# Square roots that read the sums directly, and attention's transposes one step further behind the logits

### What is the reference?

```python
def rms_norm(x, gain=None):
    xf = x.astype(jnp.float32)
    y = xf * lax.rsqrt(jnp.mean(xf * xf, axis=-1, keepdims=True) + RMS_EPS)
...
def l2_norm(x):
    xf = x.astype(jnp.float32)
    return xf * lax.rsqrt(jnp.sum(xf * xf, axis=-1, keepdims=True) + RMS_EPS)
...
def dsa_mixer(h, w_in, kv_norm, w_uk, w_uv, w_out):
...
        p = jax.nn.softmax(logits, axis=-1).astype(h.dtype)
        o_lat = jnp.einsum('bqhk,bqkr->bqhr', p, c_sel)
...
def gated_deltanet_mixer(h, w_in, conv_w, a_log, dt_bias, out_norm, w_out):
...
    q = jnp.repeat(l2_norm(q.reshape(b, t, B_K_HEADS, B_HEAD_DIM)), rep, axis=2)
    k = jnp.repeat(l2_norm(k.reshape(b, t, B_K_HEADS, B_HEAD_DIM)), rep, axis=2)
...
    o = rms_norm(o, out_norm) * jax.nn.silu(z)
```

### What does the change do?

A tile `eps` of 128x1 holds epsilon. The square roots read their sums (from the bank, or from `ssq`) with the mean's factor as scale and `eps` as bias, and free the bank themselves; VectorE's scaling passes and its `var_ready` signals are gone, and VectorE waits for the root by the bank's free semaphore. In the heads of the DeltaNet layer one root over both tiles becomes two, one for each bank. In attention the distance between logits and transposes is LAG = 3 instead of 2.

```diff
--- before.py
+++ after.py
@@ -28,6 +28,7 @@
 NARROW = 32
 SEL = min(256, T // 4)
 PAIR_STEPS = HEADS // 2 * TT
+LAG = 3
 HALF = T // 2
 HALVES = 6 * D // HALF
 C_Q, C_KV, C_QI, C_KI = 0, HEADS * HD, HEADS * HD + RANK, HEADS * HD + RANK + IH * ID
@@ -147,6 +148,7 @@
         ident = sb("ident", [P, P])
         stacked = sb("stacked", [P, NARROW])
         ones = sb("ones", [P, P])
+        eps = sb("eps", [P, 1])
         fnorm = sb("fnorm", [P, KD])
         kvn = sb("kvn", [P, 2])
         w_ring = sb("w_ring", [P, 2, KD, P])
@@ -609,16 +611,16 @@
                     if last == KD:
                         mm.then_inc(psum_full[s], 1)
 
-                for m in range(PAIR_STEPS + 3):
+                for m in range(PAIR_STEPS + LAG + 1):
                     if m < PAIR_STEPS:
                         logits(m)
-                    if m == PAIR_STEPS + 1:
+                    if m == PAIR_STEPS + LAG - 1:
                         mark("attn_out")
                         out_tile(0, 0, KD - 2)
-                    if 2 <= m < PAIR_STEPS + 2:
-                        turn_probs(m - 2)
-                    if m >= TT + 2 and (m - 2) % TT == 0:
-                        outputs((m - 2) // TT - 1)
+                    if LAG <= m < PAIR_STEPS + LAG:
+                        turn_probs(m - LAG)
+                    if m >= TT + LAG and (m - LAG) % TT == 0:
+                        outputs((m - LAG) // TT - 1)
                     if 0 < m < HALVES:
                         half_columns(m - 1)
                     if m < HALVES:
@@ -1327,6 +1329,7 @@
         @block.gpsimd
         def _(pool):
             nc.gpsimd.memset(cond[:, :, :], 0.0).then_inc(sem("cond_zero"), 1)
+            nc.gpsimd.memset(eps[:, :], EPS).then_inc(sem("cond_zero"), 1)
             nc.gpsimd.memset(ones[:, :], 1.0).then_inc(sem("consts"), 1)
             nc.gpsimd.memset(ident[:, :], 0.0).then_inc(sem("pool_zeroed"), 1)
             pool.wait_ge(sem("pool_zeroed"), 1)
@@ -1541,8 +1544,9 @@
                     if x_block:
                         act.wait_ge(*x_block(k))
                     nc.scalar.activation(hT[:, k, :], xT[:, k, :], ACT.Square).then_inc(sem("squares"), 1)
-                act.wait_ge(sem("var_ready"), t.turn("var") + 1)
-                nc.scalar.activation(rstd[:, :], rstd[:, :], ACT.Sqrt).then_inc(sem("std_ready"), 1)
+                full(2)
+                nc.scalar.activation(rstd[:, :], bank[2][:, :], ACT.Sqrt, scale=1.0 / D, bias=eps[:, 0:1]
+                                     ).then_inc(psum_free[2], 1)
                 if stage == "norm0":
                     modulations()
                 high = prelude() if prelude else None
@@ -1589,9 +1593,9 @@
                 act.wait_ge(sem("idx_ready"), 1)
                 act.sem_inc(psum_free[0], 1)
                 in_high(4)
-                act.wait_ge(sem("var_ready"), t.turn("var") + 1)
-                nc.scalar.activation(rstd[:, :], rstd[:, :], ACT.Sqrt).then_inc(sem("std_ready"), 1)
-                t.turn(2)
+                full(2)
+                nc.scalar.activation(rstd[:, :], bank[2][:, :], ACT.Sqrt, scale=1.0 / RANK, bias=eps[:, 0:1]
+                                     ).then_inc(psum_free[2], 1)
                 evac(1, relu[:, 0, :])
                 full(1)
                 nc.scalar.activation(widx[:, :, :], bank[1][:, 0:TT * IH].rearrange("p (t h) -> p t h", h=IH), ACT.Copy,
@@ -1655,13 +1659,13 @@
                         act.wait_ge(psum_full[s], marks["attn_out"][s] + m // 2)
                     nc.scalar.activation(aw[:, s, 0, :, :], w_ring[:, s, :, :], ACT.Copy).then_inc(sem(f"high_done{s}"), 1)
 
-                for m in range(PAIR_STEPS + 3):
+                for m in range(PAIR_STEPS + LAG + 1):
                     if m < PAIR_STEPS:
                         exponentials(m)
-                    if 2 <= m < PAIR_STEPS + 2:
-                        turned(m - 2)
-                    if m >= TT + 2 and (m - 2) % TT == 0:
-                        hp = (m - 2) // TT - 1
+                    if LAG <= m < PAIR_STEPS + LAG:
+                        turned(m - LAG)
+                    if m >= TT + LAG and (m - LAG) % TT == 0:
+                        hp = (m - LAG) // TT - 1
                         full(6)
                         nc.scalar.activation(o_hi[:, hp, :], bank[6][:, :], ACT.Copy).then_inc(sem("ao_high"), 1)
                     if m < HALVES:
@@ -1840,8 +1844,10 @@
                         ins.then_inc(sem("v_silu"), 1)
 
                 def roots(i):
-                    act.wait_ge(sem("var_ready"), t.turn("var", 2) + 2)
-                    nc.scalar.activation(rn[:, :, :], rn[:, :, :], ACT.Sqrt).then_inc(sem("std_ready"), 1)
+                    for q, per in ((0, 3), (1, 2)):
+                        act.wait_ge(psum_full[5 + q], marks["gdn_heads"].get(5 + q, 0) + per * i + 1)
+                        nc.scalar.activation(rn[:, q, :], bank[5 + q][:, :], ACT.Sqrt, bias=eps[:, 0:1]
+                                             ).then_inc(psum_free[5 + q], 1)
 
                 def exponentials(i, a):
 
@@ -1923,8 +1929,9 @@
                     ins.then_inc(sem("o_squares"), 1)
 
                 def deviations(n):
-                    act.wait_ge(sem("var_ready"), t.turn("var") + 1)
-                    nc.scalar.activation(ssq[:, n % 2, :], ssq[:, n % 2, :], ACT.Sqrt).then_inc(sem("std_ready"), 1)
+                    act.wait_ge(sem("o_squares"), n + 1)
+                    nc.scalar.activation(ssq[:, n % 2, :], ssq[:, n % 2, :], ACT.Sqrt, scale=1.0 / BD, bias=eps[:, 0:1]
+                                         ).then_inc(sem("std_ready"), 1)
 
                 for s in range(SOLVES):
                     for m in range(2):
@@ -1970,7 +1977,7 @@
                     weight_high(m, 1)
 
             act.wait_ge(sem("x_loaded"), 32)
-            act.wait_ge(sem("cond_zero"), 1)
+            act.wait_ge(sem("cond_zero"), 2)
             nc.scalar.activation(cond[:, :, 0:1], c_in[:, :].unsqueeze(2), ACT.Silu).then_inc(sem("cond_ready"), 1)
             norm("norm0", l=0, sh=SH_M, sc=SC_M, split=hxa)
             attention()
@@ -2023,12 +2030,7 @@
 
             def norm(stage, nth=None, to=None, between=None):
                 sync(stage)
-                full(2)
-                nc.vector.tensor_scalar(rstd[:, :], bank[2][:, :], 1.0 / D, EPS, ALU.mult, ALU.add
-                                        ).then_inc(sem("var_ready"), 1)
-                dve.wait_ge(sem("var_ready"), t.turn("var") + 1)
-                dve.sem_inc(psum_free[2], 1)
-                dve.wait_ge(sem("std_ready"), t.turn("std") + 1)
+                dve.wait_ge(psum_free[2], t.turn(2) + 1)
                 step(nc.vector.reciprocal(rstd[:, :], rstd[:, :]))
 
                 def low_of_input(k):
@@ -2049,12 +2051,7 @@
 
             def attention():
                 sync("attn")
-                full(2)
-                nc.vector.tensor_scalar(rstd[:, :], bank[2][:, :], 1.0 / RANK, EPS, ALU.mult, ALU.add
-                                        ).then_inc(sem("var_ready"), 1)
-                dve.wait_ge(sem("var_ready"), t.turn("var") + 1)
-                dve.sem_inc(psum_free[2], 1)
-                dve.wait_ge(sem("std_ready"), t.turn("std") + 1)
+                dve.wait_ge(psum_free[2], t.turn(2) + 1)
                 step(nc.vector.reciprocal(rstd[:, :], rstd[:, :]))
                 dve.wait_ge(sem("small_loaded"), 48)
                 for r in range(2):
@@ -2133,8 +2130,8 @@
                         maxima(m)
                     if m >= 1:
                         normalise(m - 1)
-                    if m >= TT + 3 and (m - 3) % TT == 0:
-                        output_low((m - 3) // TT - 1)
+                    if m >= TT + LAG + 1 and (m - LAG - 1) % TT == 0:
+                        output_low((m - LAG - 1) // TT - 1)
                 output_low(KD - 1)
                 dve.wait_ge(sem("halves_turned"), 1)
                 nc.vector.tensor_tensor(mods[:, 1, :], bank[7][:, HALF:HALF + 6 * KD], adab[:, 1, :], ALU.add
@@ -2428,13 +2425,7 @@
 
                 def normalise(i):
                     for q in range(2):
-                        full(5 + q)
-                        nc.vector.tensor_scalar(rn[:, q, :], bank[5 + q][:, :], EPS, None, ALU.add
-                                                ).then_inc(psum_free[5 + q], 1)
-                        dve.wait_ge(psum_free[5 + q], t.now(5 + q))
-                        dve.sem_inc(sem("var_ready"), 1)
-                    t.turn("var", 2)
-                    dve.wait_ge(sem("std_ready"), t.turn("std") + 1)
+                        dve.wait_ge(psum_free[5 + q], t.turn(5 + q) + 1)
                     step(nc.vector.reciprocal(rn[:, :, :], rn[:, :, :]))
                     q, k = cy[:, i % 2, 0, :], cy[:, i % 2, 1, :]
                     nc.vector.scalar_tensor_tensor(q, q, BD ** -0.5, rn[:, 0, :], ALU.mult, ALU.mult
@@ -2522,15 +2513,9 @@
                     if n < STEPS - TT:
```

(11 more changed lines are left out.)

### What did one profiled run look like?

How to read it: one execution, slowest core, us unless ns; L and a number is a source line. 1 busy time by engine, 2 the same in 40 slices (tenths; PEclk the granted TensorE clock), 3 DMA queues, 4 the chain that set the end, 5 groups by cost and what they waited for, 6 DMA issues and landing times.

```text
span 3702.0 us, 62298 instructions
## 1 busy us (share of the span) xinstructions
PE 3529.1 (95%) x19786; PEld 3115.8 (84%) x19786; DVE 2736.1 (74%) x4761; ACT 1716.8 (46%) x3164; POOL 1080.4 (29%) x763
## 2 busy tenths in 40 slices
PE   7998898999999999998998898899899999999998
PEld 4546698999999999995554487689899999999997
DVE  2744769779996888885886645386968997888886
ACT  3354444457783333334553133334456776333333
POOL 2100343444441222221343002234354443222221
PEclk9999999999999999999999999999999999999999
DMA  7662244699999999991547362235488999999995
GB/s 238 201 213 84 76 146 149 202 331 334 379 374 377 348 349 348 344 324 47 165 160 181 108 173 64 82 98 168 156 292 300 375 372 368 367 349 345 348 346 195
DMA packets 523931, 914.03 MB, mean 247 GB/s; under 512 B 70320, under 2 KB 367408, under 8 KB 515376
## 3 DMA queue, kind: packets, MB, share of 16 engines
q1 hardware_dynamic: 450096, 644.23, 51.1%
q0 software_dynamic: 73728, 268.47, 20.4%
HBM read 782.54 MB, written 130.02 MB: 247 GB/s over the span
## 4 chain that ended last, share of the span: by engine, by line
PE 42%; DVE 7%; issue 2%; DMA 1%; ACT 1%; SPq 0%; DVEq 0%; ACTq 0%; POOL 0%
PE bank L380 6%; PE bank L724 5%; PE bank L726 5%; PE bank L725 5%; PE bank L654 4%; PE bank L656 4%; PE bank L655 4%; PE bank L700 2%; PE bank L850 2%; DVE prod L2492 1%; PE bank L859 1%; PE bank L924 1%; PE bank L925 1%; PE bank L926 1%; DVE X L2494 1%
## 5 line engine op out<-in xcount | busy, mean ns | idle before, releaser
L654 PE MATMUL bank<-hx,hl 128*128 128x384 f32 (+1 forms) x2304 | 804.7, 349 | 27.4 <-DVE hl L2211 25.7
L656 PE MATMUL bank<-hx,hl 128*128 128x384 f32 (+1 forms) x2304 | 790.7, 343 | 0.0
L655 PE MATMUL bank<-hx,hl 128*128 128x384 f32 (+1 forms) x2304 | 790.6, 343 | 0.0
L724 PE MATMUL bank<-W,hl 128*128 128x384 f32 x2048 | 687.9, 336 | 8.7 <-DVE W L2351 8.7
L726 PE MATMUL bank<-W,hl 128*128 128x384 f32 x2048 | 687.6, 336 | 0.0
L725 PE MATMUL bank<-W,hl 128*128 128x384 f32 x2048 | 687.5, 336 | 0.0
L1400 POOL DMA_INDIRECT rows<-p_v,erow x256 | 262.5, 1025 | 851.8 <-DVE xtok L2358 829.8
L1400 POOL DMA_INDIRECT rows<-p_u,erow x256 | 362.7, 1417 | 404.2 <-DVE rows L2284 365.3
L654 PEld LDWEIGHTS bank<-hx,hl 128*128 128x128 f32 x2304 | 438.3, 190 | 41.0 <-issue 30.0
L1686 ACT ACTIVATE hl<-hT 128x1024 fp32r<-128x1024 f32 x272 | 288.0, 1059 | 358.2 <-PE bank L726 313.2
L1686 ACT ACTIVATE hl<-w_ring 128x1024 fp32r<-128x1024 f32 x272 | 287.4, 1057 | 344.2 <-PE bank L726 309.4
(11 more groups left out here) (336 smaller groups left out, 5176.6 us busy)
## 6 DMA issues: line engine op xcount, KB each, us to landing
w_ring<-p_u_t SPq DMA_DIRECT2D x128, 512.0 KB
hT<-p_u_t SPq DMA_DIRECT2D x128, 512.0 KB
w_ring<-p_v SPq DMA_DIRECT2D x128, 512.0 KB
hT<-p_v SPq DMA_DIRECT2D x128, 512.0 KB
act_scratch<-hT SPq DMA_DIRECT2D x256, 192.0 KB
g_scratch<-gst SPq DMA_DIRECT2D x48, 1024.0 KB
gg<-g_scratch SPq DMA_DIRECT2D x64, 768.0 KB
ua<-act_scratch SPq DMA_DIRECT2D x256, 192.0 KB
```

What stands on the lines that cost most here:

```text
L654: nc.tensor.matmul(bank[s][:, c:], hi, hx[:, 0, k, c:], start=(k == 0), stop=False)
L655: nc.tensor.matmul(bank[s][:, c:], hi, hx[:, 1, k, c:], start=False, stop=False)
L656: mm = nc.tensor.matmul(bank[s][:, c:], lo, hx[:, 0, k, c:], start=False, stop=(k == KD - 1))
L724: nc.tensor.matmul(bank[j][:, P:], hi, W[:, s, 0, :], start=first, stop=False)
```

### What were the times without the change?

| what | value |
|---|---|
| time, median of 3 | 3708.98 us (3698.15 to 3713.92) |
| profiled execution | 3703.7 us, its span 3702.0 us |
| TensorE matmul busy | 3529.1 us, 95% |
| VectorE busy | 2736.1 us, 74% |
| ScalarE busy | 1716.8 us, 46% |
| GpSimd busy | 1080.4 us, 29% |
| granted TensorE clock | 0.982 |
| attention's steps | about 207 to 330 us of the span |
| heads of the DeltaNet layer | about 1732 to 1982 us |
| its recurrence | about 2141 to 2287 us |

### What was expected?

The change acts in four places, each bound differently: 3.5 us (norms) + 8.6 (recurrence) - 1 (DeltaNet heads) + 1 (attention), about 12 us off 3709, so 3697 us, range 3683 to 3710.

### Did it help?

The kernel needs nearly the same time, 0.35% less.

The kernel after takes 3693.13 us (median of 12, 3678.80 to 3710.51) against 3710.10 us before (median of 12, 3698.15 to 3713.92). The ratio is 0.9965 with a 95% interval of 0.995 to 0.998: about 13 us off, between 7 and 19. The two medians lie further apart, 17.0 us; the single runs spread over 16 us before and 32 us after, and the text goes by the ratio with its interval.

What follows compares the result with a forecast made beforehand.

Steps and rivals of the forecast that it cites:

- The term of the recurrence: Last four recurrence steps: deleting VectorE's small pass on ssq removes two long ones, 4.45 and 4.13 us: 8.6 us won.
- The norms: Five norms: VectorE's pass of 691 ns goes, ScalarE's root keeps its price; 0.7 us each, 3.5 us won.
- The heads of the DeltaNet layer: Root waits more for ScalarE's silu than VectorE's passes; two roots replace one, 0.2 us more eight times: up to 1 us lost.
- Attention: One more step of lag relaxes only the small wait for the probabilities and lengthens the end: 1 us won.
- The fear that the hold would move to VectorE's next instruction: Slower side: attention's last transposes and outputs go out in a row, VectorE's stall moves on; then about 3714 us.

### Why the prediction held, and where its terms were off

**What the time came from.** The forecast was 3697 us, about 12 us off, and the kernel took 3693.13 us, ratio 0.9965, about 13 us off. That the two agree to a microsecond is luck: measured again, the same kernel had a ratio of 0.9944, about 21 us off, and the terms of the sum were each off by up to 3 us. The main cause lies where the forecast had its largest term: in the last four steps of the DeltaNet recurrence VectorE's small pass on the sums of squares, 128x4 elements and 161 ns as a rule, was held in three of the steps for as long as a GpSimd instruction of 4.5 us was running, and TensorE waited behind it. The forecast had the long passes, but not what held them: it said that GpSimd splits weights just then, and the three instructions compute the low parts of the gated outputs. The recurrence shrank from 146.6 to 135.3 us. With that pass removed alone the kernel had a ratio of 0.9971 and the recurrence took 135.4 us; with a pass of the same form on a spare tile put back, read by nobody, the ratio was 0.9999 and the recurrence took 145.6 us.

The Trainium skill has this as a rule (SBUF — State Buffer, Who interferes with whom): VectorE and GpSimd share a pair of ports that is an exclusive lock, `tensor_scalar` from SBUF to SBUF can take both, and the second to issue blocks entirely. This case's trace agrees: GpSimd's instruction began first each time, and each held pass ended 0.02 us after it. The same section says that an instruction with at most one SBUF input outside those modes does not contend; the state's update, which reads one operand from SBUF (beside a factor of 128x1) and one from a bank, took 1.12 us for its four instructions beside a running GpSimd instruction, as it did with GpSimd idle.

**The term of the recurrence, 8.6 us forecast, was mis-sized: it measured 11.3.** The forecast summed two long passes, 4.45 and 4.13 us, as if each delayed the rest by its own length, and had no term for what TensorE does behind its wait. Counted from one subtraction of VectorE (`vn`) to the next, and from the third to the last gated output, the end of the recurrence took 9.9, 6.7 and 14.4 us before and 5.6, 5.6 and 8.5 us after: 4.3, 1.1 and 5.9 us less. By the start times in the timelines, the two holds made what stands behind them in VectorE's queue, the update of the state and the reciprocal, 3.0 and 4.6 us late, 7.6 us together. Another 2.8 us are TensorE's own: behind waits of 4.25 and 4.29 us its products took longer, 24 of them 4.77 us where they take 2.85 after the change, at a granted clock of 0.56 (2264 to 2270 us) and 0.66 (2278 to 2283 us), where it is 1.00 after the change. With the pass on the spare tile it was 0.72 behind the first wait (2272 to 2278 us). The remaining 0.9 us lie in the last low parts and the last gated output. A third pass, of 2.29 us in the step between, was held for 2.1 us and cost nothing that shows by itself: it ended 0.1 us before the products that the next update of the state waits for.

**The norms, 3.5 us forecast, measured 3.0.** From the start of the scaling pass to the reciprocal it was 1.4 us in the first norm and 1.3 in the last; from the start of the root it is now 0.8 and 0.7, so 0.6 us for each of the five, if the three between are like them. In the last norm it reached the end of the kernel: from the start of the scaling pass to the end of the span it was 14.2 us in each of the four executions with that pass, and from the start of the root 13.5 or 13.6 us in the four without. The pass of 691 ns went, but the root, taken at an unchanged price, rose from 629 to 687 ns. The small root, which stayed in SBUF, rose from 197 to 288 ns. The Trainium skill gives about 93 ns for each operand that is a pointer to a 128x1 tile (ScalarE: Activation LUTs, What ACT_TABLE_LOAD costs). Here the trace agrees for the small root, with 91 ns.

**The heads of the DeltaNet layer, 1 us of loss forecast, show neither a loss nor a gain.** From the first convolution to the last product of keys and queries the first pair of profiled executions had 265.0 us before and 266.4 after. But four executions with the old roots took 265.0, 265.0, 266.1 and 266.2 us, and four with the new ones 264.9, 266.1, 266.4 and 266.4, so the 1.4 us is no more than two executions of one kernel differ by. The price was off: two roots of about 630 ns were forecast, 0.2 us more in each of eight heads, and each took 684 ns, 0.3 us more. The step held, that ScalarE's own chain sets the root there and not VectorE's passes: VectorE's wait grew from 13.0 to 26.8 us, and the time did not fall.

**Attention, 1 us won by the longer lag, is a step that failed, in its mechanism.** The forecast said that the wait for the banks would stay and only the small wait for the probabilities would go. The wait at the banks fell from 14.1 us to between 9.7 and 10.5, and a wait for the modulation's weights, which come by DMA, rose from 1.8 us to between 11.3 and 12.2. With the lag alone the kernel took 3706.27 us against 3705.71, ratio 1.0001 (0.9984 to 1.0018). So the lag is worth nothing that these runs can tell from nothing. The 7.9 us that attention took longer in the first profiled execution of the kernel after did not come back in two others with the lag (128.7 and 127.0 us, against 129.5 before). Its waits were no longer than theirs, 23.3 us of TensorE's time from 203 to 340 us against 23.7 and 23.5, but the granted clock of that stretch was 0.90 against 0.98 and 0.99; why it was lower there is open. With the distance of 2 the waits were 16.7 to 20.0 us and the granted clock 0.91 to 0.94. So with the longer lag TensorE waited more, and in two executions of three its clock was higher; that the lag is what raised it is not shown.

**The fear that the hold would move to VectorE's next instruction** was not borne out in the recurrence to an extent that matters: the reciprocal took 0.17 us beside a running GpSimd instruction, and only the subtraction of the low parts in the last steps took 2.07 us for 1.76. It did come true once elsewhere. With lag 3 one normalising pass in attention fell on GpSimd's split of a weight tile. In the kernel after VectorE's row counts two of these passes, and GpSimd's instruction ends at 320.14 us:

```profile
317.45 2.98 DVE L2119 TENSOR_SCALAR prob<-prob,rinv 128x512 f32<-128x512 f32 x2
```

```profile
317.58 2.56 POOL L1361 TENSOR_TENSOR aw<-w_ring,aw 128x1024 fp32r<-128x1024 f32 x1 [4.14 <-ACT aw L1660]
```

The longest such pass took 488 ns before, and 2569 to 2575 ns in each of the three executions at lag 3. The lag alone still had a ratio of 1.0001, so this hold cost nothing that shows.

**Open.** Removing the one pass gave 0.9971; all the roots without the lag gave 0.9942 and, the second time, 0.9954; the whole change 0.9965 and 0.9944. The norms' 3.0 us account for 0.0008 of the difference; the intervals (0.9951 to 0.9991, 0.9922 to 0.9962) overlap, and what lies between is not explained.

### What carries over to other kernels?

Look for the maximum beside the median of an instruction: a pass of 161 ns that once takes 4453 has been held, and its start and end, laid beside GpSimd's, say by what. Deleting such a pass is worth the delay that the hold caused on the path of the critical engine, and not its own work: two holds here gave 7.6 us and the slower products behind them 2.8, a third hold of 2.1 us beside the path gave nothing, and VectorE's scaling passes in the DeltaNet heads, 11 us of work, were worth nothing either. Shortening one wait can lengthen another: here the wait for the banks fell by some 4 us and that for the weights rose by 10, so ask what the next wait would be.

### What did the hardware show that was not expected?

The stretch in which the experts' values are summed by TensorE has two lengths. Taken from VectorE's clearing of the sum tile to the first (last) transposes behind it, it was 545.7 to 548.6 us in eleven cases of sixteen (two layers in eight profiled executions) and 556.0 to 559.1 us in the other five, with the kernels mixed over both. The rows that follow are 100 us out of it in the kernel before, and then in the one with all roots and lag 2 (stretch, length, busy time of PE, PEld, DVE, ACT and POOL with counts, granted clock, DMA share, GB/s):

```profile
1300.00:1400.00 100.00, 100.00 (x578) 100.00 (x578) 82.89 (x97) 35.57 (x49) 24.25 (x24) 1.00 0.97 348
```

```profile
1300.00:1400.00 100.00, 100.00 (x568) 100.00 (x567) 81.17 (x95) 34.99 (x48) 23.24 (x23) 1.00 0.95 339
```

The data rate is 348 GB/s in one and 339 in the other, and TensorE begins 578 products in one and 568 in the other, at the same granted clock. Two layers of 11 us each are larger than the whole effect of the change: the profiled execution of the second kernel was long in both, and its span was 3712.7 us while the median of its runs was 3684.99. What picks the length is open. For a change of a third of a per cent, a single execution's span says nothing; the stretch in which the change acts does.
